# Gate rows without GpSimd: one wide comparison on VectorE, two rows on ScalarE

## The diff under test

GpSimd makes no rows any more. VectorE makes the eight gated rows singly as before, then six plain rows in one `tensor_tensor` comparison of 128 x 768 whose two inputs are both broadcast. ScalarE makes two plain rows; their squares now go to a double-buffered place and are issued after the Relu of the group before, and the Relu of group n+2 follows the copy of group n. One wait of TensorE's goes with GpSimd's signal.

```diff
-POOLQ = 4
+PLAINQ = 6
-ACTQ = 3
+ACTQ = 2
-        key_gap = ga.rearrange("p a s -> p (a s)")[:, 0:ACTQ * P].rearrange("p (q k) -> p q k", q=ACTQ)
+        key_gap = ga.rearrange("p a (q k) -> p a q k", q=ACTQ)
 # TensorE
                     pe.wait_ge(*gated_rows.at("a", l, n + 1))
-                    pe.wait_ge(*plain_rows.at("a", l, n + 1))
                     pe.wait_ge(*act_rows.at("a", l, n + 1))
 # ScalarE
+                def key_gaps(n):
+                    at = n * TOKG + PLAINQ
+                    for q in range(ACTQ):
+                        act.activation(key_gap[:, n % 2, q], iota[:], ACT.Square, bias=pairsT[:, 1, at + q:at + q + 1], scale=-1.0)
                 def one_hot(n):
                     act.wait_ge(*gates_full.two_before("a", l, n + 1))
-                    at = n * TOKG + POOLQ
-                    for q in range(ACTQ):
-                        act.activation(key_gap[:, q], iota[:], ACT.Square, bias=pairsT[:, 1, at + q:at + q + 1], scale=-1.0)
                     act.drain()
-                    act.activation(rows[:, n % 2, 1, POOLQ:POOLQ + ACTQ, :], key_gap, ACT.Relu, bias=1.0, scale=-1.0)\
+                    act.activation(rows[:, n % 2, 1, PLAINQ:TOKG, :], key_gap[:, n % 2], ACT.Relu, bias=1.0, scale=-1.0)\
                         .then_inc(act_rows.sem, 1)
-                    act.drain()
...
+                key_gaps(0)
                 one_hot(0)
+                key_gaps(1)
+                one_hot(1)
+                key_gaps(2)
                 for n in range(S // TOKG):
-                    if n + 1 < S // TOKG:
-                        one_hot(n + 1)
                     if n == 0 and EARLY[l]:
                         early_gelu(EARLY[l] - 1)
                     if n + 1 == S // TOKG and not EARLY[l]:
                         u_high(0, 0, 0)
                     gates_out(n)
+                    if n + 2 < S // TOKG:
+                        one_hot(n + 2)
+                    if n + 3 < S // TOKG:
+                        key_gaps(n + 3)
 # GpSimd
-                nc.gpsimd.wait_ge(*turns.emptied_at("a", l, "pairs0"))
-                nc.gpsimd.sem_inc(passed["pool"], 1)
-                for n in range(S // TOKG):
-                    nc.gpsimd.wait_ge(*gates_full.two_before("a", l, n + 1))
-                    nc.gpsimd.sem_inc(passed["pool"], 1)
-                    for q in range(POOLQ):
-                        tok = n * TOKG + q
-                        ins = nc.gpsimd.tensor_scalar(rows[:, n % 2, 1, q, :], iota[:], pairsT[:, 1, tok:tok + 1],
-                                                      None, ALU.is_equal)
-                    ins.then_inc(plain_rows.sem, 1)
 # VectorE, after the eight gated rows
-                    for q in range(POOLQ + ACTQ, TOKG):
-                        tok = n * TOKG + q
-                        ins = dve.tensor_scalar(rows[:, n % 2, 1, q, :], iota[:], pairsT[:, 1, tok:tok + 1], None,
-                                                ALU.is_equal)
-                    ins.then_inc(gated_rows.sem, 1)
+                    at = n * TOKG
+                    dve.tensor_tensor(rows[:, n % 2, 1, 0:PLAINQ, :], spread(iota[:], 1, PLAINQ),
+                                      spread(pairsT[:, 1, at:at + PLAINQ], 2, P), ALU.is_equal).then_inc(gated_rows.sem, 1)
```

More of the change, by code:

```diff
@@ L299, in two_blocks @@
         gated_rows = Signal(sem("gated_rows"), a=S // TOKG)
-        plain_rows = Signal(sem("plain_rows"), a=S // TOKG)
         act_rows = Signal(sem("act_rows"), a=S // TOKG)
```

## The program it belongs to

```python
top, pos = lax.top_k(cand, PEER_TOPK)
eidx = jnp.take_along_axis(cidx, pos, axis=-1)      # i1 * 128 + i2
gate = jax.nn.softmax(top, axis=-1)
...
u = expert_u[ec]
act = jax.nn.gelu(jnp.einsum('td,thkd->thk', hc, u), approximate=False)
return jnp.einsum('thk,thkd->td', gc * act, expert_v[ec])
```

## Where the time went without the edit

| what | value |
|---|---|
| time, median of 3 runs | 3090.32 us (3085.27 to 3091.12) |
| the profiled execution's span | 3090.2 us |
| TensorE busy over the span | 2954.5 us (96%) |
| VectorE / ScalarE / GpSimd busy | 1979.7 / 1319.7 / 274.9 us |
| gated rows, L2675, 512 of them | 152.9 us busy, mean 368 ns of one |
| GpSimd's plain rows, L2263, 256 | 152.9 us busy, mean 613 ns |
| ScalarE: square L1929, 192 / Relu L1931, 64 / copy L1939, 64 | mean 394 / 523 / 1013 ns |
| the gate stage, layer 0 / layer 1 (first to last start of L1303) | about 281 to 363 us / 1344 to 1426 us |

### One profiled run, no edit

How to read it: one execution, slowest core, us unless ns; L and a number is a source line. 1 busy time by engine, 2 the same in 40 slices (tenths; PEclk the granted TensorE clock), 3 DMA queues, 4 the chain that set the end, 5 groups by cost and what they waited for, 6 DMA issues and landing times.

```text
span 3090.2 us, 49370 instructions
## 1 busy us (share of the span) xinstructions
PE 2954.5 (96%) x17506; PEld 2574.5 (83%) x17506; DVE 1979.7 (64%) x3642; ACT 1319.7 (43%) x2114; POOL 274.9 (9%) x398
## 2 busy tenths in 40 slices
PE   8897899999999999988999999998999999999999
PEld 4684799999999876877999999998978898988897
DVE  4769866677777634797666666665656655555764
ACT  1245844444444412566444444444443434434433
POOL 0027600000000000473000000000000000000000
PEclk9899999999999998999999999999999999999999
DMA  8532156767666642303555565565334454423454
GB/s 328 199 115 82 54 185 219 234 227 231 225 231 231 211 149 82 144 8 97 190 185 185 196 195 192 189 195 190 108 133 164 162 179 155 176 109 143 160 181 150
DMA packets 130809, 524.33 MB, mean 170 GB/s; under 512 B 17981, under 2 KB 28093, under 8 KB 108025
## 3 DMA queue, kind: packets, MB, share of 16 engines
q1 hardware_dynamic: 120648, 508.13, 47.8%
q10 hardware_dynamic: 10034, 14.52, 1.4%
HBM read 519.44 MB, written 3.16 MB: 169 GB/s over the span
## 4 chain that ended last, share of the span: by engine, by line
PE 81%; DVE 8%; ACT 6%; DMA 1%; issue 1%; DVEq 1%; ACTq 1%; POOL 0%; SPq 0%
PE prob_ps L1318 22%; PE acc L1330 22%; PE acc L966 6%; PE acc L1549 6%; PE acc L1562 6%; PE acc L951 3%; PE acc L925 2%; PE acc L1496 2%; ACT arena L1939 2%; PE turn_ps L1074 2%; PE acc L904 2%; PE acc L1521 1%; ACT arena L1929 1%; PE acc L1048 1%; ACT slab L1931 1%
## 5 line engine op out<-in xcount | busy, mean ns | idle before, releaser
L1318 PEld LDWEIGHTS prob_ps<-hTr,utr 128*128 128x128 f32 x5856 | 734.4, 191 | 26.1 <-issue 8.3
L1318 PE MATMUL prob_ps<-hTr,utr 128*128 128x256 f32 x5856 | 745.5, 284 | 1.7 <-DVE utr L2686 1.2
L1330 PE MATMUL acc<-vr,wtr 128*128 128x512 f32 x2964 | 718.9, 391 | 1.2 <-DVE vr L2711 1.2
L1330 PEld LDWEIGHTS acc<-vr,wtr 128*128 128x128 f32 x2964 | 541.1, 189 | 104.3 <-issue 1.8
L2711 DVE TENSOR_TENSOR vr<-slab,vr 128x1024 fp32r<-128x1024 f32 x246 | 301.4, 1225 | 406.8 <-ACT vr L1977 406.6
L1977 ACT CAST vr<-slab 128x1024 fp32r<-128x1024 f32 x246 | 258.3, 1050 | 578.8 <-PE acc L1330 570.2
L2686 DVE TENSOR_TENSOR utr<-slab,utr 128x1024 fp32r<-128x1024 f32 x244 | 297.3, 1218 | 12.9 <-ACT utr L1950 12.9
L2240 POOL TENSOR_TENSOR small<-small 128x1 f32<-128x1 f32 (+4 forms) x29 | 26.2, 904 | 2666.2 <-DVE small L2303 1459.0
L1950 ACT CAST utr<-slab 128x1024 fp32r<-128x1024 f32 x244 | 255.5, 1047 | 8.2 <-DMA slab<-in_peer_u 3.4
L2961 DVE TENSOR_TENSOR slab_lo<-slab,w_hi 128x2048 fp32r<-128x2048 f32 x64 | 143.8, 2288 | 122.2 <-ACT w_hi L2206 122.2
L2206 ACT CAST w_hi<-slab 128x2048 fp32r<-128x2048 f32 x64 | 119.2, 1908 | 157.9 <-DMA slab<-in_pack_b 149.9
(11 more groups left out here) (310 smaller groups left out, 4179.4 us busy)
## 6 DMA issues: line engine op xcount, KB each, us to landing
slab<-in_pack_b SPq DMA_DIRECT2D x132, 1024.0 KB, 4.9
slab<-in_peer_v SPq DMA_DIRECT2D x255, 512.0 KB, 3.5
slab<-in_peer_u SPq DMA_DIRECT2D x244, 512.0 KB, 4.6
arena<-in_pack_a SPq DMA_DIRECT2D x84, 512.0 KB, 4.7
slab<-in_pack_a SPq DMA_DIRECT2D x40, 1024.0 KB, 7.0
arena<-in_peer_u SPq DMA_DIRECT2D x6, 1024.0 KB, 14.6
slab<-in_pack_b SPq DMA_DIRECT2D x4, 832.0 KB, 5.3
arena<-in_pack_a SPq DMA_DIRECT2D x2, 1024.0 KB, 18.3
```

Source lines behind the costliest of these rows:

```text
L1318: ins = pe.matmul(prob_ps[:, m % 2, 0:S], utr[:, m % 2, uh, k * P:k * P + P], hTr[:, hh, k, :], start=(k == 0 and n == 0), stop=(k == KD - ...
L1330: ins = pe.matmul(y_ps[:, t, n, :], wtr[:, m % 2, wh, t * P:t * P + P], v[:, vh, n * 512:n * 512 + 512], start=first and k == 0, stop=last ...
```

## On the chip

Run time went up by 0.54%.

| | before | after |
|---|---|---|
| time, median (lowest to highest), 4 runs each | 3089.72 us (3085.27 to 3091.12) | 3108.01 us (3105.46 to 3112.50) |
| ratio, 95% interval | | 1.0054 [1.0040, 1.0068] |
| span of the profiled execution | 3090.2 us | 3106.8 us |
| first to last gate matmul, layer 0 | 281.1 to 363.2 us | 282.5 to 375.5 us |
| first to last gate matmul, layer 1 | 1344.5 to 1425.8 us | 1359.6 to 1451.1 us |

The kernel became slower by 0.54%. The two gate stages, from first to last matmul, grew from 82.1 to 93.0 us and from 81.3 to 91.5 us: 21.1 us together. Everything outside of them took 4.5 us less (2922.3 against 2926.8 us).

What follows compares the result with a forecast made beforehand. The prediction took the gate stage to be bound by VectorE and ScalarE, then by VectorE alone. 64 periods of 0.37 us more, 24 us, less about 1 us at the handover gave 3090 + 23 = 3113 us, between 3103 and 3122 us.

Steps and rivals of the forecast that it cites:

- The period of VectorE: Gate stage after the change: 2.04 us of gated rows plus 0.89 us of comparison make 2.93 us, 0.37 us more.
- The length of the comparison: VectorE's 768-element comparison in the gate stage: 957 ns, some 0.07 us of it overlapping the next instruction.
- GpSimd's silence as a gain: Gate stage: without GpSimd beside it, VectorE's gated rows take 0.255 us each against 0.29, eight 2.04 us.
- The prediction's way to a kernel that is not slower: Gate stage: gated rows alone every 0.20 us, period 2.49 us, kernel 3086 us; chance of faster 0.08.
- What bounded the stage before: Gate stage: VectorE and ScalarE both full at a 2.56 us period; ScalarE falls to about 2.1 us, stops binding.
- The hand-over: From the first layer's gate stage to the next stage: ScalarE's earlier cast wins about 1 us back.
- The sum: Both layers' gate stages: 64 periods, each 0.37 us longer, add 24 us.
- a loss of clock in the gate stage: TensorE, busy a smaller share, might lose its full clock, giving a larger loss; no size or own chance given.

## Review

### Why the prediction was right, and the term that was not in it

**The main cause.** The change makes VectorE the only engine that sets the gate stage, with 2.92 us of work for each group of eight tokens where the period had been 2.56 us; 62 periods (31 between the groups of each of two layers) of 0.36 us are 22 us, the two stages grew by 21.1 us, and the kernel took 3108.0 us in place of 3089.7 us. That VectorE's load is what sets it was shown by cutting the wide comparison from six rows to one with everything else of the change in place: it fell from 0.87 to 0.20 us from start to start, the period from 2.92 to 2.25 us, and the kernel from 3108.0 to 3070.6 us.

**The period of VectorE.** The prediction made it 2.93 us from eight gated rows at 0.255 us and a comparison of 0.89 us. Both held: 0.256 us and 0.87 us, together 2.92 us. The length of the comparison, worked out as 957 ns from instructions on two tensors with 256 and 1024 elements, was 941 ns. It costs about a nanosecond per element: 412 ns for 256 elements and 940 ns for 768, which is 1.03 ns each. A cast, which reads one tensor, costs half of that in these kernels: 295 ns for 256 elements and 695 ns for 1024, 0.52 ns each. The Trainium skill, in "VectorE: DVE Perf Modes", section "Why `tensor_tensor` can't do 2×_2P or 4×", says that an operation on two tensors has no read port left for fetching two elements of one tensor at a time; the trace agrees, by 1.03 ns an element for this comparison against 0.52 ns for the cast.

**GpSimd's silence as a gain.** The prediction took 0.035 us off each gated row (0.255 us from start to start in place of 0.29), read from a moment in which GpSimd had stopped. This held, and it is GpSimd's doing: with three unused comparisons per group put back on GpSimd beside the changed kernel, eight gated rows took 2.23 us instead of 2.05 and the kernel 3122.2 us instead of 3108.0. The gain is 0.27 us a period (eight times 0.29 less 0.256) and the price 0.63 us (a comparison of 0.87 us for a single row of 0.24 us); the difference is the 0.36 us. The prediction's way to a kernel that is not slower, gated rows every 0.20 us, did not happen.

**What bounded the stage before.** The prediction said that VectorE and ScalarE were both full before, and that ScalarE would fall to 2.1 us and stop binding. Both held; ScalarE then waited 0.82 us a period for TensorE. The kernel before without GpSimd's plain rows took 3091.35 us against 3091.33 us (ratio 1.0005 [0.9993, 1.0017]): VectorE then waited 0.22 us a period, and ScalarE's copy, three squares and Relu held 2.56 us alone. With both relieved, in the changed kernel with one plain row on VectorE, the period was 2.25 us. That the relief of ScalarE alone would have bought nothing is argued from VectorE's rows, which had no gap before; no run relieved ScalarE alone. The change relieved ScalarE and loaded VectorE.

**The parts of the loss.** With GpSimd's four rows left to it, two rows in VectorE's comparison and two on ScalarE, the kernel took 3095.4 us, 4 us over the kernel before (ratio 1.0018 [1.0005, 1.0030]), at a period of 2.64 us, and its two stages were 3.9 us longer. The row moved from ScalarE is that part. The four moved from GpSimd are the greater one, the other 17.2 us of the stages: they add some 0.53 us to the comparison (412 ns to 940 ns) and give 0.25 us of it back on the gated rows, and the period goes from 2.64 to 2.92 us.

**The hand-over.** ScalarE has its cast for the next stage done earlier; the prediction gave this 1 us. In the first layer the last gate matmul to the next stage's first matmul was 363.2 to 364.67 us before and 375.5 to 376.24 us after, which is 0.7 us.

**Where the last 5 us are.** The prediction was 3113 us and the time 3108.0 us. The sum took 64 periods of 0.37 us, 23.7 us, where 62 of 0.36 us counted, 22.3 us; the stages themselves grew by 21.1 us, 2.6 us less than the sum. The other term was not in the sum: outside the stages the profiled execution was 4.5 us shorter than the one before (2922.3 against 2926.8 us). It lost 1.4 us ahead of the first stage and 2.8 us between the two, and won 8.7 us after the second (1655.7 against 1664.4 us). There TensorE was granted its full clock in stretches where it had been near 1.2 GHz before, such as 2365 to 2376 us against 2345 to 2356 us (ahead of the latter it had been busy for 3.69 of 5 us at full clock), and the same 16 matmuls in them took 2.03 us in place of 3.65 us. The mean clock of the whole was 0.982 against 0.979. The prediction had feared the opposite, a loss of clock in the gate stage; there the clock was 0.98 and 1.00 in the two layers, before and after, and the matmuls kept a median of 275 ns.

The mean clock of single runs sets this term apart. The kernel before, in its 19 runs beside the experiments, took 3098.2 us at a mean clock of 0.977 and 3080.3 us at 0.984. Its nine runs at 0.980 took 3088.3 to 3093.2 us (median 3091.3), and the one run of the changed kernel at 0.980 took 3112.5 us; its one run at 0.982 took 3085.8 us, and the changed kernel's two 3107.4 and 3108.6 us. So at equal clock the change cost 21 to 23 us, as the stages say. This comparison is across two sessions, and a step of 0.001 in the mean clock goes with some 2.5 us. Whether the change itself moves the slow stretches stays open: the changed kernel's four runs lie at 0.980 to 0.983, inside the range of the kernel before, and each kernel has one trace.

### What to carry to other kernels

When a stage is fed by several engines, add up each one's work per period before moving any: here ScalarE and VectorE both stood at 2.56 us, relief of VectorE alone bought nothing, and load on VectorE cost its full 0.36 us times the number of periods. A helper engine whose instructions slow a neighbour still pays if it carries more than it costs: GpSimd's four rows cost VectorE 0.27 us a period, and making them on VectorE cost 0.53 us (the comparison of 256 elements took 412 ns, that of 768 took 940 ns). One wide instruction saves the fixed part of each row but not the elements; price it from the trace's own instructions of the same kind in two sizes. And compare runs at equal mean clock where they have it: here that turned 18 us between two medians into the 21 us of the stages.

### What the runs showed of the hardware

GpSimd and VectorE did not slow each other evenly. Beside VectorE's wide comparison of 768 elements, which reads two tensors, GpSimd's comparison that began 0.16 us after it took 1.27 us where one beside the gated rows took 0.60 us, while the wide comparison stayed at 0.95 us against 0.94. Beside VectorE's comparison of 256 elements GpSimd's, begun 0.09 us after it, took 0.79 us. Beside the gated rows it was VectorE that paid, 0.06 to 0.07 us for each GpSimd comparison (0.18 us for three with the unused comparisons, 0.27 us for four in the kernel before), and GpSimd's stayed at 0.60 us.

The Trainium skill, in "SBUF — State Buffer", section "Who interferes with whom", says that VectorE and GpSimd share one pair of ports as an exclusive lock, for which a VectorE instruction that reads two tensors from SBUF, or runs in a two-port mode, contends with GpSimd, and that the one that comes second is blocked until the first has finished. The 1.27 us and the 0.79 us agree with it in kind: there GpSimd came second. The gated rows, which read one tensor, fit neither way: without a two-port mode they would not contend by that rule, and in one a row that came second would wait for the whole of GpSimd's comparison. No run here shows which mode they run in. In the kernel before they started 0.25 and 0.33 us apart in turn (281.74, 281.99, 282.32, 282.57 us) while GpSimd's comparisons of 0.61 us ran one after another, so two began within each and none waited for its end. Yet GpSimd did cost them time. There the measurement decides.

The stretches of lower clock outside the edited stage moved between kernels and with them 7 us of time (2922.3 to 2929.2 us), a third of what the change itself did to its stage. The time at the lower clock differs between runs of one kernel as well: the kernel before took 3080.3 us at a mean clock of 0.984 and 3098.2 us at 0.977.
